# The delta-rule branch's z projection in half panels inside the SSD part

### Which function is being tuned?

```python
proj = h @ w_in
q, k, v, z_a, b_a, a_a, z_s, x_s, b_s, c_s, dt_s = jnp.split(proj, offsets, axis=-1)
...
o_a = gdn_chunked(q, k, v, g, beta)
o_a = rms_norm(o_a, gdn_norm_w) * jax.nn.silu(z_a.reshape(bsz, s, GDN_HEADS, GDN_DV).astype(f32))
...
xbc = jax.nn.silu(causal_dwconv(jnp.concatenate([x_s, b_s, c_s], axis=-1), ssd_conv_w, ssd_conv_b))
...
y = ssd_chunked(xs_, dt, a_neg, bm, cm)
...
mix = jnp.concatenate([o_a, o_s], axis=-1) @ w_out
```

```python
acs = jnp.cumsum(jnp.moveaxis(adt_i, 1, -1), axis=-1)
lmat = jnp.exp(jnp.where(causal, acs[..., :, None] - acs[..., None, :], -jnp.inf))
cb = jnp.einsum("blgn,bsgn->bgls", c_i, b_i)
y_diag = jnp.einsum("bgls,bghls,bsghp->blghp", cb, lmat, xdt_i)
y_off = jnp.einsum("blgn,bghpn,bghl->blghp", c_i, state, jnp.exp(acs))
decay_s = jnp.exp(acs[..., -1:] - acs)
state = state * jnp.exp(acs[..., -1])[..., None, None] + jnp.einsum(
    "bsgn,bghs,bsghp->bghpn", b_i, decay_s, xdt_i)
```

### What does the change do?

The z projection of the delta-rule branch moves behind dt in the order of panels and is cut into 16 half panels of 12 matmuls. TensorE runs six of them while the SSD part is prepared, six after chosen heads and four behind the chunk states. ScalarE's and VectorE's shares of the z panels (upper and lower parts of the weights, bank read-out, Silu, gate product) are written at chosen places of their lists. The gate's buffers are `acc` and `part` in place of `pair_a`. C-B, off-diagonal and state products go to banks 4 to 7, since the z panels use the lower ones. Two waits change: x times dt waits for the eight turned x blocks and no longer for C-B, and the broadcasts of heads 0 and 1 are issued ahead of the wait for it.

```diff
--- before.py
+++ after.py
@@ -227,9 +227,9 @@
     columns("gdn_qkv", w_in2, G_Q, 4, 6)
     narrow("gdn_b", w_in2, G_B, 8)
     narrow("gdn_a", w_in2, G_A, 8)
-    columns("gdn_z", w_in2, G_Z, 4, 2)
     columns("ssd_xbc", w_in2, S_X, 4, 3)
     narrow("ssd_dt", w_in2, S_DT, 16)
+    columns("gdn_z", w_in2, G_Z, 4, 2)
     columns("ssd_z", w_in2, S_Z, 4, 2)
     wo2 = kblocks(T["w_out_2"][0])
     seg("out2", 8, 2, lambda i, j: wo2[:, 8 * (j % 2):8 * (j % 2) + 8, bass.ds(i * (4 * P) + j // 2 * P, P)], [8] * 8, P, [1, 3, 5, 7])
@@ -1088,6 +1088,7 @@
     z_act, z_dve = sem("z_act"), sem("z_dve")
     conv_sum = sem("conv_sum")
     s_bc, s_exp, s_m, s_y, s_yc = (sem("ssd_" + n) for n in ("broadcast", "decay", "masked", "diag", "diag_kept"))
+    s_row = sem("ssd_rows")
     s_cb, s_cbc, s_st, s_std, s_off, s_offd, s_dx = (sem("ssd_" + n) for n in ("cb", "cb_kept", "state", "state_kept", "off", "off_kept", "dx"))
     y_mm, y_kept, y_sq, y_ss, y_rt, y_done = (sem("y_" + n) for n in ("turned", "kept", "square", "sum", "root", "done"))
     post_done = sem("post_done")
@@ -1202,19 +1203,24 @@
 
     l2_blocks = [(qkv[:, b, :], P, -1, whole) for b in range(16)]
 
+    def turn_block_pe(pe, x, e, first):
+        if e >= 2:
+            pe.wait_ge(tok2_done, first + e - 1)
+        for c in range(QB):
+            mm = pe.transpose(ps[4 + e % 2][:, c * P:(c + 1) * P], x[:, c * P:(c + 1) * P], ident)
+        mm.then_inc(tok2_mm, 1)
+
+    def turn_block_act(act, x, e, first):
+        act.wait_ge(tok2_mm, first + e + 1)
+        act.activation(x, ps[4 + e % 2][:, :], ACT.Copy).then_inc(tok2_done, 1)
+
     def turn_pe(pe, blocks, first):
-
         for e, x in enumerate(blocks):
-            if e >= 2:
-                pe.wait_ge(tok2_done, first + e - 1)
-            for c in range(QB):
-                mm = pe.transpose(ps[4 + e % 2][:, c * P:(c + 1) * P], x[:, c * P:(c + 1) * P], ident)
-            mm.then_inc(tok2_mm, 1)
+            turn_block_pe(pe, x, e, first)
 
     def turn_act(act, dsts, first):
         for e, x in enumerate(dsts):
-            act.wait_ge(tok2_mm, first + e + 1)
-            act.activation(x, ps[4 + e % 2][:, :], ACT.Copy).then_inc(tok2_done, 1)
+            turn_block_act(act, x, e, first)
 
     g_turn_in = [qkv[:, 8 + n, :] for n in range(8)] + [qkv[:, 16 + n, :] for n in range(8)]
     g_turn_out = [ktok[:, n, :] for n in range(8)] + [qkv[:, 16 + n, :] for n in range(8)]
@@ -1492,6 +1498,45 @@
                 dve.tensor_tensor(dst[:, n, :], dst[:, n, :], pair_a[:, j % 2, :], ALU.mult).then_inc(z_dve, 1)
 
 
+    z_gate = (acc, part)
+
+    def z_half_pe(pe, p, half):
+        s = segs["gdn_z"]
+        slot = (s.base + p) % RING
+        if half == 0:
+            pe.wait_ge(w_split, s.base + p + 1 + RING)
+            pe.wait_ge(bank_read, s.group + p + 1)
+        for k in range(4 * half, 4 * half + 4):
+            wh, wl = w_hi[:, slot, k, :], w_lo[:, slot, k, :]
+            out = ps[(s.group + p) % BANKS][:, :]
+            pe.matmul(out, wh, u_hi[:, k, :], start=k == 0, stop=False)
+            pe.matmul(out, wh, u_lo[:, k, :], start=False, stop=False)
+            mm = pe.matmul(out, wl, u_hi[:, k, :], start=False, stop=k == DK - 1)
+        if half:
+            mm.then_inc(w_used, 1)
+
+    def z_upper_act(act, p):
+        upper_part(act, segs["gdn_z"].base + p + LEAD)
+
+    def z_silu_act(act, first):
+        for p in (first, first + 1):
+            act.wait_ge(bank_read, segs["gdn_z"].group + p + 1 + BANKS)
+            act.activation(z_gate[p % 2][:, :], z_gate[p % 2][:, :], ACT.Silu).then_inc(z_act, 1)
+
+    def z_keep_dve(dve, p):
+        s = segs["gdn_z"]
+        dve.wait_ge(w_used, s.base + p + 1 + RING)
+        if p >= 2:
+            dve.wait_ge(z_dve, p - 1)
+        dve.tensor_tensor(z_gate[p % 2][:, :], ps[(s.group + p) % BANKS][:, :], rms[:, :], ALU.mult).then_inc(bank_read, 1)
+        lower_parts(dve, s.base + p + 1 + LEAD)
+
+    def z_gate_dve(dve, first):
+        for p in (first, first + 1):
+            dve.wait_ge(z_act, p + 1)
+            dve.tensor_tensor(o_a[:, p, :], o_a[:, p, :], z_gate[p % 2][:, :], ALU.mult).then_inc(z_dve, 1)
+
+
     dt_r, acs_r, s_tmp = part[0:16, :], sst[0:16, 0, :], sst[0:16, 1, :]
     ACS, DT, EAC, NAC, GLB, DEC = (sv[:, n, :, :] for n in range(6))
 
@@ -1525,17 +1570,44 @@
 
         return x[:, c, 8 * g:8 * g + 8].rearrange("p (b t) -> p b t", b=4).unsqueeze(3).broadcast_to([P, 4, 2, 64])
 
-    def ssd_pe(pe):
+    s_turn_in = [xbc[:, b, :] for b in range(10)]
+    s_turn_out = [xt[:, b, :] for b in range(10)]
+    Z_IN_DIAG = {1: (3, 0), 4: (3, 1), 6: (4, 0), 9: (4, 1), 11: (5, 0), 14: (5, 1)}
+    Z_IN_STATE = ((6, 0), (6, 1), (7, 0), (7, 1))
+
+    def ssd_prepare_pe(pe):
+        def turns(*blocks):
+            for e in blocks:
+                pe.wait_ge(conv_kept, 24 + e + 1)
+                turn_block_pe(pe, s_turn_in[e], e, 16)
+
+        z_half_pe(pe, 0, 0)
+        turns(0, 1)
+        z_half_pe(pe, 0, 1)
+        z_half_pe(pe, 1, 0)
+        turns(2, 3)
+        z_half_pe(pe, 1, 1)
+        small_ssd_pe(pe)
+        turns(4, 5)
+        z_half_pe(pe, 2, 0)
+        turns(6, 7)
+        z_half_pe(pe, 2, 1)
+        turns(8, 9)
+        pe.wait_ge(conv_kept, 36)
         pe.wait_ge(tok2_done, 26)
         for g in range(2):
             for c in range(QB):
                 cc = slice(c * P, (c + 1) * P)
-                mm = pe.matmul(ps[g][:, cc], xbc[:, 8 + g, cc], xbc[:, 10 + g, cc], start=True, stop=True)
+                mm = pe.matmul(ps[4 + g][:, cc], xbc[:, 8 + g, cc], xbc[:, 10 + g, cc], start=True, stop=True)
             mm.then_inc(s_cb, 1)
-        pe.wait_ge(s_dx, 1)
+
+    def ssd_pe(pe):
+        ssd_prepare_pe(pe)
 
         def broadcast(n):
-            if n >= 2:
+            if n < 2:
+                pe.wait_ge(s_cbc, n + 1)
+            else:
                 pe.wait_ge(s_exp, n - 1)
             pe.matmul(ps[4 + n % 2][:, :], identb, cbf[:, 2 * P:6 * P], start=True, stop=False)
             broadcast_row(pe, ps[4 + n % 2][:, :], row_g, 16, n, SEQ, False, True).then_inc(s_bc, 1)
@@ -1549,11 +1621,16 @@
                 mm = pe.matmul(ps[6 + n % 2][:, c * 64:(c + 1) * 64], pair_b[:, n % 2, c * P:(c + 1) * P], r, start=True, stop=True)
             mm.then_inc(s_y, 1)
 
+        pe.wait_ge(s_row, 1)
         broadcast(0)
+        broadcast(1)
+        pe.wait_ge(s_dx, 1)
         for n in range(16):
-            if n < 15:
+            if 1 <= n < 15:
                 broadcast(n + 1)
             diag(n)
+            if n in Z_IN_DIAG:
+                z_half_pe(pe, *Z_IN_DIAG[n])
         for c in range(QB):
             for g in range(2):
                 e = 2 * c + g
@@ -1563,15 +1640,32 @@
                     pe.wait_ge(s_std, e - 1)
                     if c > 1:
                         pe.wait_ge(s_offd, e - 3)
-                    pe.matmul(ps[g][:, :], xbc[:, 10 + g, cc], sst[:, g, :], start=True, stop=True).then_inc(s_off, 1)
+                    pe.matmul(ps[4 + g][:, :], xbc[:, 10 + g, cc], sst[:, g, :], start=True, stop=True).then_inc(s_off, 1)
                 if c < QB - 1:
                     pe.wait_ge(s_dx, e + 2)
-                    pe.matmul(ps[2 + g][:, :], xt[:, 8 + g, cc], dx[:, g, :], start=True, stop=True).then_inc(s_st, 1)
-
-    def ssd_act(act):
+                    pe.matmul(ps[6 + g][:, :], xt[:, 8 + g, cc], dx[:, g, :], start=True, stop=True).then_inc(s_st, 1)
+            z_half_pe(pe, *Z_IN_STATE[c])
+
+    def ssd_prepare_act(act):
+        def turns(*blocks):
+            for e in blocks:
+                turn_block_act(act, s_turn_out[e], e, 16)
+
+        z_upper_act(act, 0)
+        turns(0, 1)
+        z_upper_act(act, 1)
+        turns(2, 3)
+        small_ssd_act(act)
+        turns(4, 5, 6, 7)
+        z_silu_act(act, 0)
+        z_upper_act(act, 2)
+        turns(8, 9)
         for g in range(2):
             act.wait_ge(s_cb, g + 1)
-            act.activation(cbt[:, g, :], ps[g][:, :], ACT.Copy).then_inc(s_cbc, 1)
+            act.activation(cbt[:, g, :], ps[4 + g][:, :], ACT.Copy).then_inc(s_cbc, 1)
+
+    def ssd_act(act):
+        ssd_prepare_act(act)
 
         def keep(n):
             act.wait_ge(s_y, n + 1)
@@ -1586,20 +1680,37 @@
             x.then_inc(s_exp, 1)
             if n:
                 keep(n - 1)
+            if n in (2, 7, 12):
+                z_upper_act(act, 3 + n // 5)
+            if n == 8:
+                z_silu_act(act, 2)
         keep(15)
+        z_silu_act(act, 4)
+        z_upper_act(act, 6)
+        z_upper_act(act, 7)
+        z_silu_act(act, 6)
 
     def ssd_dve(dve, st):
-        dve.wait_ge(s_cbc, 2)
+        z_keep_dve(dve, 1)
+        dve.wait_ge(tok2_done, 24)
         for g in range(2):
             for c in range(QB):
                 x = ssd_heads(xt, g, c)
                 st.done(dve.tensor_tensor(x, x, ssd_rep(DT, g, c), ALU.mult))
         dve.sem_inc(s_dx, 1)
-
+        z_gate_dve(dve, 0)
```

(34 more changed lines are left out.)

### Where does the old version spend its time?

How to read it: one execution, slowest core, us unless ns; L and a number is a source line. 1 busy time by engine, 2 the same in 40 slices (tenths; PEclk the granted TensorE clock), 3 DMA queues, 4 the chain that set the end, 5 groups by cost and what they waited for, 6 DMA issues and landing times.

```text
span 2652.1 us, 32094 instructions
## 1 busy us (share of the span) xinstructions
PE 2500.1 (94%) x13027; PEld 1981.6 (75%) x13038; DVE 1343.2 (51%) x2030; ACT 874.8 (33%) x1457; POOL 120.6 (5%) x156
## 2 busy tenths in 40 slices
PE   8999999997989999999999997888996899999997
PEld 6888888874445888888888877677885688788886
DVE  5544344436673446554433763343364552877723
ACT  4222223322444223322222433433335232433321
POOL 0000000000232000000000000232000000000000
PEclk9999999897799999999999996988996789999998
DMA  5333343310000333333333330000130023233331
GB/s 161 96 96 93 103 112 108 87 52 0 1 1 16 96 96 115 88 96 96 97 98 92 95 83 14 2 1 2 47 90 24 18 78 96 65 96 96 96 98 54
DMA packets 366419, 189.04 MB, mean 71 GB/s; under 512 B 11329, under 2 KB 363841, under 8 KB 366273
## 3 DMA queue, kind: packets, MB, share of 16 engines
q1 hardware_dynamic: 366272, 187.00, 24.8%
HBM read 184.87 MB, written 2.10 MB: 71 GB/s over the span
## 4 chain that ended last, share of the span: by engine, by line
PE 89%; DVE 6%; ACT 3%; issue 1%; DMA 0%; POOL 0%; another core or an unknown queue 0%; DVEq 0%; SPq 0%; ACTq 0%; POOLq 0%
PE ps L407 24%; PE ps L409 24%; PE ps L408 24%; PE ps L655 2%; PE ps L926 1%; PE ps L674 1%; PE ps L893 1%; PE ps L1549 1%; PE ps L789 1%; PE ps L1333 1%; PE ps L1338 1%; PE ps L1343 1%; PE ps L519 1%; PE ps L477 1%; PE ps L335 1%
## 5 line engine op out<-in xcount | busy, mean ns | idle before, releaser
L407 PE MATMUL ps<-u_hi,w_hi 128*128 128x512 f32 x1968 | 779.1, 396 | 0.9 <-DVE qkv L1469 0.9
L408 PE MATMUL ps<-u_lo,w_hi 128*128 128x512 f32 x1968 | 769.5, 391 | 0.0
L409 PE MATMUL ps<-u_hi,w_lo 128*128 128x512 f32 x1968 | 769.4, 391 | 0.0
L362 DVE TENSOR_TENSOR w_lo<-w_raw,w_hi 128x1024 fp32r<-128x1024 f32 (+2 forms) x366 | 422.7, 1156 | 274.4 <-ACT w_hi L378 273.5
L378 ACT ACTIVATE w_hi<-w_raw 128x1024 fp32r<-128x1024 f32 (+2 forms) x366 | 365.6, 1000 | 446.2 <-PE ps L409 443.0
L407 PEld LDWEIGHTS ps<-u_hi,w_hi 128*128 128x128 f32 x1968 | 368.1, 187 | 88.0 <-issue 4.9
L408 PEld LDWEIGHTS ps<-u_lo,w_hi 128*128 128x128 f32 x1968 | 368.0, 187 | 85.7 <-issue 5.9
L409 PEld LDWEIGHTS ps<-u_hi,w_lo 128*128 128x128 f32 x1968 | 367.8, 187 | 81.7 <-issue 0.8
L409 PE MATMUL ps<-mid_hi,w_lo 128*128 128x512 f32 x528 | 208.6, 395 | 0.0
L407 PE MATMUL ps<-mid_hi,w_hi 128*128 128x512 f32 x528 | 208.6, 395 | 0.0
L408 PE MATMUL ps<-mid_lo,w_hi 128*128 128x512 f32 x528 | 208.5, 395 | 0.0
(11 more groups left out here) (373 smaller groups left out, 2889.8 us busy)
## 6 DMA issues: line engine op xcount, KB each, us to landing
w_raw<-w_in_dram SPq DMA_DIRECT2D x101, 512.0 KB, 3.8
w_raw<-ffn_w_gate_dram SPq DMA_DIRECT2D x44, 512.0 KB, 3.8
w_raw<-ffn_w_up_dram SPq DMA_DIRECT2D x44, 512.0 KB, 3.9
w_raw<-w_up_dram SPq DMA_DIRECT2D x44, 512.0 KB, 3.8
w_raw<-ffn_w_down_dram SPq DMA_DIRECT2D x32, 512.0 KB, 4.1
w_raw<-w_out_dram SPq DMA_DIRECT2D x24, 512.0 KB, 4.0
w_raw<-w_down_dram SPq DMA_DIRECT2D x16, 512.0 KB, 4.0
w_raw<-ffn_w_down_dram SPq DMA_DIRECT2D x16, 384.0 KB, 3.4
```

Of the source, the lines that this page charges most:

```text
L362: dve.tensor_tensor(lo, raw, hi.bitcast(F32), ALU.subtract).then_inc(w_split, 1)
L407: pe.matmul(out, wh, h_k, start=k0 + k == 0, stop=False)
L408: pe.matmul(out, wh, l_k, start=False, stop=False)
L409: mm = pe.matmul(out, wl, h_k, start=False, stop=end)
```

### How long did it take before?

| | |
|---|---|
| time, median of 3 executions | 2650.37 us (2649.69 to 2651.83) |
| the profiled execution, its span | 2652.1 us |
| TensorE matmuls busy | 2500.1 us (94%) |
| TensorE weight loads busy (beside the matmuls) | 1981.6 us (75%) |
| VectorE busy | 1343.2 us (51%) |
| ScalarE busy | 874.8 us (33%) |
| GpSimd busy | 120.6 us (5%) |
| HBM, mean over the span | 71 GB/s |
| chain that ended last, by engine | TensorE 89%, VectorE 6%, ScalarE 3%, issue 1% |

### Did it help?

Faster: a run takes 1.1% less time than it did.

The kernel after takes 2622.24 us (median of 4 executions, 2620.36 to 2623.86), the kernel before on the same chip 2650.61 us: a ratio of 0.9889, 95% interval 0.9877 to 0.9901, or 28.4 us less. The profiled execution spans 2621.1 us in place of 2652.1.

What follows compares the result with a forecast made beforehand. TensorE was taken as the bound: dense z projection in front, idle stretches, heads at clock 0.50. Terms -43.7 + 4 + 14 + 6 = -20 us gave 2630 us, 8 in 10 between 2614 and 2651.

Steps and rivals of the forecast that it cites:

- the added terms: Growth forecast where the half panels go: 4 us in the preparation, 14 in the heads, 6 in the states.
- Step 1: Front of the SSD part: the dense z projection's 192 matmuls leave, taking 43.7 us away.
- Step 2: Preparation: six half panels fit 20 idle TensorE us; only 4 us added, for ScalarE table changes and VectorE's z work.
- Step 3: Heads: six half panels keep the clock up for most heads; 39 us become some 53, 14 more.
- Step 4: Chunk states: they end on VectorE, so 6 us are added for its keeps, splits and gates.
- The way to a slower kernel: Clock stays at 0.50 from the first gap: heads +30 us, preparation +11, states +16, about 2663 us; slower given 0.12.

### Why was the prediction right?

The forecast was 2630 us, from 20 us less; measured were 2622.2 us, 28.4 less. Its direction and reason were right; one term had the wrong sign, one was too large. What the forecast priced, the filling of other stages with the projection, came out at 21.7 us against the 20 forecast (with the projection back in front the stretch took 206.5 us, with the whole change 184.8). What it left out is the new order of the preparation, which brought 9.1 us by itself. All three of the added terms came out below the forecast, so nothing cancelled.

**The main cause.** A dense projection of 43.5 us left the front of the SSD part and now runs where TensorE was waiting, or where its clock was at half, and against the same kernel without the half panels these stretches grew by 21.8 us, half of what the projection takes. This is shown by putting the projection back in front and keeping everything else of the change: the kernel then took 2643.9 us against 2653.1 before, only 9.1 us of the gain, and the stretch from the delta rule to the SSD branch's z projection took 206.5 us in place of 184.8. So about two thirds of the gain is the filling, and about a third is the new order of the preparation, which would have come without any half panel.

**Where the filling gains.** One half panel takes 2.72 us (43.52 / 16) in front. Against the kernel with the projection in front, the six in the preparation cost 5.3 us in place of 16.3 (27.62 against 22.35), the six among the heads 12.9 in place of 16.3 (53.88 against 40.98), and the four in the states 3.6 in place of 10.9 with the turns of y behind them. The gain is 11.1, 3.4 and 7.3 us: most of it in the preparation, where TensorE had waited for the short chain of dt on ScalarE and VectorE, and in the states, where it waits for VectorE. (Counted to head 0's first diagonal product, the preparation's 5.3 are 4.8 and the heads' 12.9 are 13.4.) Running the four halves of the states dense behind the states cost 5.5 us of stretch, which bears out most of that term's 7.3; the preparation's is worked out from the traces alone.

By the timelines it is VectorE's z work that costs the time in the preparation, not TensorE's half panels. VectorE's timeline of the kernel after, from the end of x times dt to the mask products of heads 0 and 1:

```profile
1981.98 0.69 DVE L1537 TENSOR_TENSOR qkv<-qkv,acc 128x512 f32<-128x512 f32 x1
1982.59 0.68 DVE L1537 TENSOR_TENSOR qkv<-qkv,part 128x512 f32<-128x512 f32 x1
1983.19 0.68 DVE L1531 TENSOR_TENSOR acc<-ps,rms 128x512 f32<-128x512 f32 x1
1983.79 1.22 DVE L362 TENSOR_TENSOR w_lo<-w_raw,w_hi 128x1024 fp32r<-128x1024 f32 x1
1984.92 1.29 DVE L1708 TENSOR_TENSOR pair_b<-pair_b,xbc 128x512 f32<-128x512 f32 x2
```

The first four instructions, z work all of them, put 2.9 us more between the two than with the projection in front, and x times dt itself starts 1.9 us later behind dt's matmuls, behind another read-out and subtraction of VectorE's; together that is the 4.8. TensorE waited 3.48 us for the mask product and ran the first two heads at half the clock. Placing these four behind the first mask product was not tried.

**Step 1, 43.7 us leave the front: right.** The projections went from 114.50 to 70.96 us, 43.5 less. (The forecast's own rows, 194 matmuls in 44.00 us, give 43.5 for 192 as well.)

**Step 2, the preparation grows by 4 us: wrong in sign.** It shrank by 4.5 (32.16 to 27.62). The step took the six half panels as hidden in 20 us of idle TensorE time and added 4 for ScalarE's and VectorE's z work, and it left out that the same diff reorders the preparation: four of the ten turns move ahead of dt's products, x times dt no longer waits for C-B, and two broadcasts are issued ahead of the wait for it. That alone shortened it by 9.8 us, to 22.35 (by 8.4 if counted to head 0's first diagonal product); the half panels' work then added 5.3, near the 4 that were forecast for it. With just the wait for C-B put back, head 0's first product came 5.6 us later and the time rose to 2629.1 us, so this one line is worth some 5.6 of the 28.4 us (2629.1 against 2653.1 before is a ratio of 0.9910, the whole change 0.9889). The profile before had shown it: VectorE waited 6.5 us for the kept C-B before x times dt, which needs none of it, and started 25.20 us behind dt's matmuls; with the new order and no half panel it started after 18.88.

**Step 3, the heads grow by 14 us if the clock comes up: right in size.** The step expected six dense half panels to keep the clock up for most of the heads. They grew by 12.9 us, and the granted clock was 0.87 in the mean of the heads, in place of 0.50. The clock rose six matmuls into the first half panel among the heads (start to start 0.43 us, then 0.23), and fell once more when ScalarE's Silu with its two table loads kept TensorE waiting for 3.65 us. What the step did not see is that the places do not matter: with the same six halves dense ahead of head 0 the kernel took 2621.2 us, within the noise of 2622.2. The block kept the clock up for nine heads, which then ran at 1.8 us each, and the last seven fell back to 2.46. The Trainium skill ("TensorE: Matmul & The Clock Gate", Part 1: The HAM clock gate) says that "the default state is throttled, and activity releases the throttle". The dense half panels agree: the clock rose in both that met it at half. The heads of the kernel before are a case that this sentence does not settle: they stayed at 0.50 for 41 us although the records show TensorE busy for 19.66 of 21.00 us of them.

**Step 4, the states grow by 6 us: too much.** They grew by 2.4, and the turns of y by 1.2. VectorE got 3.5 us more of work there (18.90 to 22.43 us busy), while the state products ran at clock 1.00 in place of 0.73 and VectorE's waits became shorter (4.2 to 3.2 us).

**The way to a slower kernel, 2663 us with the clock at 0.50 throughout: did not happen.** The granted clock stayed at 1.00 throughout the preparation and the states, and was down only for the first two heads and after the Silu; that is read from the trace, and no run here kept the clock at 0.50 with the half panels in place.

### What carries over to other kernels?

Work with no reader for a long time (here a gate) is worth cutting into pieces and running where the engine waits for others: price each place by what the stretch grows, not by the engine's idle time in it, and expect places where the engine is busy at a low clock to bring little (here 3.4 of 16.3 us). When a diff moves work, read its waits line by line as well: one wait that was stricter than the data needed was worth a fifth of this gain. A function of another table set, put into the middle of a loop that ScalarE feeds, costs its two table loads on the path of the loop, and here the clock fell behind it; that is read from the trace, and no run moved the function out of the loop.

### What did the runs show of the hardware?

- In the kernel before, the heads stayed at a granted clock of 0.50 for 41 us with TensorE's records 94% busy. Entered at 1.00 behind a dense block, nine of them kept 1.00 for 16 us, at a lower busy share (12.57 of 16.10 us); with the projection in front, where they stand behind a wait of 2.58 us, only the first two did (0.96 until 2027.6 us, then 0.50). Which property of the stream decides this was not separated.
- A change of ScalarE's tables took 1.28 us each way in the rows, with the next function 0.01 us behind the load. The Trainium skill ("ScalarE: Activation LUTs", What ACT_TABLE_LOAD costs) gives about 1.283 us for the load, which the rows confirm, and about 1.38 us of drain besides, which they do not show.
